# Key tiles of at most 64 columns, heads in pairs, and output units begun during the second softmax, in a two-layer hybrid step

## The diff under test

The key projections of the latent attention write two heads side by side, on partitions 0 to 63 and 64 to 127 of banks 4 and 5, in place of four banks; TensorE's wait for the copy of the queries moves behind them. The window scores alternate between the two key heads. The causal products come in two halves (`i` = 1, then 0), each key tile has at most 64 columns, and the zeroing on GpSimd is gone. VectorE copies the first half of them before it divides softmax 0. The recurrence outputs use one bank for each direction, so that they are copied and added in one instruction each. Output unit 0 (blocks 4 to 7) is moved ahead of the second transposes of probabilities, and blocks 4 to 7 of output unit 1 stand around the latent values.

```diff
--- before.py
+++ after.py
@@ -75,8 +75,9 @@
 ADA = KB
 NSP = 3 * DEPTH
 N_OUT = D // 256
-OUT_BANK = (2, 3, 4, 1, 6, 0, 2, 3)
-OF_BANK = (2, 3, 4, 1)
+OUT_BANK = (4, 1, 2, 3, 6, 0, 4, 1)
+OF_BANK = (2, 3)
+KEY_TILES = (((0, 32),), ((0, 64),), ((0, 64), (64, 32)), ((0, 64), (64, 64)))
 AT_BANK = ((6, 7), (0, 1))
 ADA_BANK = 7
 ADA_IN = ((1, 2, 3), (4, 5))
@@ -399,8 +400,8 @@
                 kvout_copied=1,
                 mk_done=1, mk_copied=1, qrot_done=1, qrot_used=1, kr_ready=1,
                 scores=2, negmax=2, exps=2, probs=2, p_turned=2, p_copied=2, pv_done=2, pv_copied=2,
-                kr_zeroed=1, keys_zeroed=1, attn_zeroed=1, diffs=1, decays=1, recur_ready=1, kd_turned=1, kd_copied=1, st_done=1, st_copied=1,
-                at_done=1, at_masked=1, of_done=2, of_copied=1, o_sq=1, o_mean=1, o_rstd=1, o_ready=1,
+                kr_zeroed=1, attn_zeroed=1, diffs=1, decays=1, recur_ready=1, kd_turned=1, kd_copied=1, st_done=1, st_copied=1,
+                at_done=2, at_masked=1, of_done=2, of_copied=1, o_sq=1, o_mean=1, o_rstd=1, o_ready=1,
                 out_half=N_OUT, mix_added=KB,
                 route_sums=1, route_copied=1, route_done=1, route_exp=1, mask_ready=1, ranks_done=1, gates_ready=1,
                 h_turned=1, hhi_done=1, h_split=1, ssilu=1, shid=1,
@@ -552,10 +553,6 @@
 
                 wait(pool, "moe_added", l, 0)
                 pool.memset(krT[0:NOPE], 0.0).then_inc(S["kr_zeroed"][0], 1)
-
-                wait(pool, "h_ready", l, KB)
-                wait(pool, "h_ready_lat", l, KB)
-                pool.memset(K23[:, 0, :, 3 * CK:], 0.0).then_inc(S["keys_zeroed"][0], 1)
 
                 wait(pool, "recur_ready", l, 1)
                 wait(pool, "flip_copied", l, 1)
@@ -793,10 +790,10 @@
                 mm(ps[0:HQ, 3, 256:384], C["swap_m"][0:HQ, 0:HQ], krT[:, 1, :], start=True, stop=True)\
                     .then_inc(S["krot_done"][0], 1)
 
-                wait(pe, "mq_copied", l, 1)
                 tr(ps[:, 4, 384:384 + HQ], krT[:, 0, :], HQ)
-                for h, bank in enumerate((4, 5, 0, 1)):
-                    m = mm(ps[0:NOPE, bank, 0:3 * T], wkv[:, h, 0:NOPE], ckvT[:].rearrange("p n t -> p (n t)"),
+                for h in range(MH):
+                    r = 64 * (h % 2)
+                    m = mm(ps[r:r + NOPE, 4 + h // 2, 0:3 * T], wkv[:, h, 0:NOPE], ckvT[:].rearrange("p n t -> p (n t)"),
                            start=True, stop=True)
                 m.then_inc(S["mk_done"][0], 1)
 
@@ -806,6 +803,7 @@
                         m = mm(ps[:, 6, cb * TT:(cb + 1) * TT], C[m_], F1[:, cb, h].rearrange("p g t -> p (g t)"),
                                start=(h == 0), stop=(h == 1))
                 m.then_inc(S["fn2_done"][0], 1)
+                wait(pe, "mq_copied", l, 1)
                 mm(ps[0:HQ, 7, :].rearrange("p (h t) -> p h t", h=MH), C["swap_m"][0:HQ, 0:HQ], qT[:, :, T:TT], start=True, stop=True)\
                     .then_inc(S["qrot_done"][0], 1)
 
@@ -839,13 +837,15 @@
                 wait(pe, "mv_copied", l, 1)
                 wait(pe, "kvout_copied", l, 1)
                 wait(pe, "krot_used", l, 1)
-                for h in range(SH):
-                    r, c = h // 2, h % 2
-                    q = u2(U_SQ)[64 * r:64 * r + 64, c, :]
-                    k = u2(U_SK)[64 * r:64 * r + 64, 0, :]
-                    score(ps[:, 4 + r, c * T:(c + 1) * T], q[:, 0:T], k[:, 0:T])
-                    score(ps[:, 2 + r, c * TT:c * TT + T], q[:, T:TT], k[:, T:TT])
-                    m = score(ps[:, 2 + r, c * TT + T:(c + 1) * TT], q[:, T:TT], kcT[64 * r:64 * r + 64, :])
+                sq = [[u2(U_SQ)[64 * r:64 * r + 64, c, :] for c in range(2)] for r in range(2)]
+                sk_ = [u2(U_SK)[64 * r:64 * r + 64, 0, :] for r in range(2)]
+                for c in range(2):
+                    for r in range(2):
+                        score(ps[:, 2 + r, c * TT:c * TT + T], sq[r][c][:, T:TT], sk_[r][:, T:TT])
+                    for r in range(2):
+                        score(ps[:, 2 + r, c * TT + T:(c + 1) * TT], sq[r][c][:, T:TT], kcT[64 * r:64 * r + 64, :])
+                    for r in range(2):
+                        m = score(ps[:, 4 + r, c * T:(c + 1) * T], sq[r][c][:, 0:T], sk_[r][:, 0:T])
                 m.then_inc(S["scores"][0], 1)
 
                 wait(pe, "fn2_copied", l, 1)
@@ -855,18 +855,18 @@
                                start=(cb == 0), stop=(cb == 1))
                 m.then_inc(S["fn3_done"][0], 1)
 
-                wait(pe, "keys_zeroed", l, 1)
                 wait(pe, "qrot_used", l, 1)
-                wait(pe, "fn3_copied", l, 1)
-                for j in range(NCK):
-
-                    w = (j + 1) * CK if j < 2 else P
-                    for n in range(8):
-                        for r in range(2):
-                            m = mm(ps[0:w, AT_BANK[r][n // 4], (n % 4) * T + j * CK:(n % 4) * T + (j + 1) * CK],
-                                   Kt[j][64 * r:64 * r + 64, n, 0:w], Qt[64 * r:64 * r + 64, n, j * CK:(j + 1) * CK],
-                                   start=True, stop=True)
-                m.then_inc(S["at_done"][0], 1)
+                for i in (1, 0):
+                    if i == 0:
+                        wait(pe, "fn3_copied", l, 1)
+                    for j in range(NCK):
+                        for n in range(4 * i, 4 * i + 4):
+                            for s_, w in KEY_TILES[j]:
+                                for r in range(2):
+                                    m = mm(ps[s_:s_ + w, AT_BANK[r][i], (n % 4) * T + j * CK:(n % 4) * T + (j + 1) * CK],
+                                           Kt[j][64 * r:64 * r + 64, n, s_:s_ + w], Qt[64 * r:64 * r + 64, n, j * CK:(j + 1) * CK],
+                                           start=True, stop=True)
+                    m.then_inc(S["at_done"][0], 1)
 
                 transpose_probs(0)
 
@@ -887,7 +887,7 @@
                 values(0, swa_v)
 
                 def of_out(d, q, g, r):
-                    return ps[64 * r:64 * r + 64, OF_BANK[2 * d + r], (q * NG + g) * T:(q * NG + g + 1) * T]
+                    return ps[64 * r:64 * r + 64, OF_BANK[d], (q * NG + g) * T:(q * NG + g + 1) * T]
 
                 for q in range(HP):
                     for d in range(2):
@@ -904,12 +904,6 @@
                                        start=False, stop=(q == HP - 1 and g == NG - 1), skip_group_check=True)
                     m.then_inc(S["of_done"][0], 1)
 
-                transpose_probs(1)
-
-                wait(pe, "o_sq", l, 1)
-                mm(B(1), C["mean_h"], Qt[:, 0:4, :].rearrange("p n t -> p (n t)"), start=True, stop=True)\
-                    .then_inc(S["o_mean"][0], 1)
-
                 def project(j, h, blocks):
 
                     w = slot(UNIT_AT["out", l, j]).rearrange("p (b n) -> p b n", b=KB)
@@ -919,22 +913,33 @@
                     return m
 
                 unit_full(pe, UNIT_AT["out", l, 0])
+                wait(pe, "at_masked", l, 1)
+                wait(pe, "pv_copied", l, 1)
                 project(0, 0, (4, 5, 6, 7))
                 project(0, 1, (4, 5, 6, 7))
 
+                transpose_probs(1)
+
+                wait(pe, "o_sq", l, 1)
+                mm(B(3), C["mean_h"], Qt[:, 0:4, :].rearrange("p n t -> p (n t)"), start=True, stop=True)\
+                    .then_inc(S["o_mean"][0], 1)
+                unit_full(pe, UNIT_AT["out", l, 1])
+                wait(pe, "of_copied", l, 1)
+                project(1, 0, (4, 5, 6, 7))
+
                 values(1, lambda h, c: vM[:, (1, 2, 0)[c], h * MV:(h + 1) * MV])
+                wait(pe, "o_rstd", l, 1)
+                project(1, 1, (4, 5, 6, 7))
 
                 for j in range(N_OUT):
-                    if j > 0:
+                    if j > 1:
                         unit_full(pe, UNIT_AT["out", l, j])
-                    if j == 2:
-                        wait(pe, "p_copied", l, 2)
                     for h in range(2):
                         if j == 3:
                             wait(pe, "mix_added", l, h + 1)
-                        if j > 0:
+                        if j > 1:
                             project(j, h, (4, 5, 6, 7))
-                        else:
+                        if j == 0:
                             wait(pe, "pv_copied", l, 2)
                             wait(pe, "o_ready", l, 1)
                         m = project(j, h, (0, 1, 2, 3))
@@ -1275,8 +1280,9 @@
                 copy(o_ckv[:], ps[:, 3, 384:512], "mv_copied")
                 wait(act, "mk_done", l, 1)
                 copy(o_kr[:], ps[:, 4, 384 + NOPE:384 + NOPE + ROPE], "kvout_copied")
-                for h, bank in enumerate((4, 5, 0, 1)):
-                    c = copy(kT[0:NOPE, h].rearrange("p n t -> p (n t)"), ps[0:NOPE, bank, 0:3 * T])
+                for h in range(MH):
+                    r = 64 * (h % 2)
```

(35 more changed lines are left out.)

## What the kernel has to compute

```python
def trunk_layer(x, cvec, P, l, lb, ropes, cache):
    ...
    o_mla, n_mla = mla_mixer(u_mla, ...)        # softmax attention, 4 heads of 64 + 32
    o_hg, n_hg = hgrn_mixer(u_hg, ...)          # gated recurrence, both directions, chunks of 32
    o_fn = fourier_mixer(u_fn, P['fn_w'][l])
    o_swa, n_swa = swa_mixer(u_swa, ...)        # softmax attention with sinks, 4 heads, 2 key heads
    mix = jnp.einsum('btk,kd->btd', jnp.concatenate([o_mla, o_hg, o_fn, o_swa], axis=-1), P['w_out'][l])
    x = x + g1 * mix
    ...                                         # norm, 64 experts, top 6

def hgrn2_chunk_scan(q, k, v, logf, s0):
    ...
    G = jnp.cumsum(r(logf).astype(jnp.float32), axis=-2)
    mask = jnp.tril(jnp.ones((C, C), dtype=bool))
    decay = jnp.exp(jnp.where(mask[:, :, None], G[..., :, None, :] - G[..., None, :, :], -jnp.inf))
    A = jnp.einsum('nbhtsd,nbhsd->nbhts', qc[..., :, None, :] * decay, kc)
    ...
    o = o_intra + o_inter
```

## Baseline

| | before |
|---|---|
| time, median of 3 (range) | 1514.52 us (1512.78 to 1517.49) |
| the profiled execution: its own time, its span | 1514.39 us, 1512.6 us |
| TensorE matmul busy, share of the span | 1436.5 us, 95% |
| VectorE, ScalarE, GpSimd busy | 27%, 20%, 3% |
| mean granted TensorE clock | 0.979 |
| chain that ended last, TensorE's share | 92% |
| chain that ended last, DMA's share | 3% |
| expert up and gate matmuls (L1080), share of that chain | 29% |
| output projection matmuls (L917), share of that chain | 4% |

### Profiler output for the unedited kernel

How to read it: one execution, slowest core, us unless ns; L and a number is a source line. 1 busy time by engine, 2 the same in 40 slices (tenths; PEclk the granted TensorE clock), 3 DMA queues, 4 the chain that set the end, 5 groups by cost and what they waited for, 6 DMA issues and landing times.

```text
span 1512.6 us, 24939 instructions
## 1 busy us (share of the span) xinstructions
PE 1436.5 (95%) x10171; PEld 997.1 (66%) x10171; DVE 401.9 (27%) x782; ACT 303.0 (20%) x567; POOL 42.9 (3%) x79
## 2 busy tenths in 40 slices
PE   5999899999999799999989999999999979999996
PEld 2666778666666466666667678766666656666664
DVE  1231433222222022222234132522222212222223
ACT  2232420111111011111134141211111111111112
POOL 2100003000000000000000100000000000000000
PEclk9999999999999899999999989999999999999999
DMA  9999035999999599999979802389999987999991
GB/s 364 389 402 332 3 112 187 388 420 422 422 420 409 208 384 415 423 421 422 416 269 324 284 28 84 111 324 418 422 422 417 422 324 299 414 422 419 422 421 73
DMA packets 104067, 501.98 MB, mean 332 GB/s; under 512 B 8780, under 2 KB 46032, under 8 KB 48720
## 3 DMA queue, kind: packets, MB, share of 16 engines
q1 hardware_dynamic: 101488, 496.38, 81.8%
q0 software_dynamic: 2528, 4.88, 1.0%
HBM read 499.49 MB, written 1.74 MB: 331 GB/s over the span
## 4 chain that ended last, share of the span: by engine, by line
PE 92%; DMA 3%; ACT 2%; DVE 1%; issue 1%; SPq 0%; POOL 0%; DVEq 0%; ACTq 0%
PE ps L1080 29%; PE ps L1107 15%; PE ps L1002 9%; PE ps L1009 8%; PE ps L714 4%; PE ps L917 4%; PE ps L594 4%; PE ps L724 3%; PE ps L604 2%; PE ps L977 2%; DMA ring<-in_w_in 1%; PE ps L1044 1%; DMA ring<-in_w_ada 1%; PE ps L1061 1%; PE ps L758 1%
## 5 line engine op out<-in xcount | busy, mean ns | idle before, releaser
L1080 PE MATMUL ps<-ring,hslots 128*64 128x256 f32 x4096 | 453.1, 379 | 8.3 <-issue 5.9
L1080 PEld LDWEIGHTS ps<-ring,hslots 128*64 128x64 f32 x4096 | 297.5, 137 | 178.7 <-issue 43.6
L1107 PE MATMUL ps<-ring,hidT 128*64 128x512 f32 x1024 | 233.8, 598 | 0.0
L1002 PE MATMUL ps<-sel,h_hi 128*128 128x256 f32 x544 | 147.8, 306 | 0.0
L1107 PEld LDWEIGHTS ps<-ring,hidT 128*64 128x64 f32 x1024 | 67.8, 136 | 118.2 <-issue 109.6
L1002 PE MATMUL ps<-sel,h_lo 128*128 128x256 f32 x544 | 135.3, 282 | 0.0
L1009 PE MATMUL ps<-slotT,y_hi 128*128 128x256 f32 x528 | 130.0, 284 | 5.1 <-DVE y_lo L1738 5.1
L1009 PE MATMUL ps<-slotT,y_lo 128*128 128x256 f32 x528 | 130.0, 284 | 0.0
L1738 DVE SCALAR_TENSOR_TENSOR y_lo<-ps,gslot,y_hi 128x1024 fp32r<-128x1024 f32 x64 | 82.2, 1284 | 176.3 <-ACT y_hi L1364 176.3
L1002 PEld LDWEIGHTS ps<-sel,h_hi 128*128 128x128 f32 x544 | 103.1, 190 | 24.7 <-issue 24.6
L1722 DVE TENSOR_TENSOR hid<-ps,silu_g 128x256 f32<-128x256 f32 x64 | 27.2, 425 | 344.8 <-ACT silu_g L1353 344.8
(11 more groups left out here) (321 smaller groups left out, 1244.8 us busy)
## 6 DMA issues: line engine op xcount, KB each, us to landing
ring<-in_moe_w_gate SPq DMA_DIRECT2D x128, 1024.0 KB, 7.8
ring<-in_moe_w_up SPq DMA_DIRECT2D x128, 1024.0 KB, 9.5
ring<-in_moe_w_down SPq DMA_DIRECT2D x128, 1024.0 KB, 11.1
ring<-in_w_ada SPq DMA_DIRECT2D x48, 1024.0 KB, 11.8
ring<-in_w_in SPq DMA_DIRECT2D x18, 1024.0 KB, 10.5
ring<-in_w_out SPq DMA_DIRECT2D x8, 1024.0 KB, 10.1
ring<-in_sh_w_gate SPq DMA_DIRECT2D x2, 1024.0 KB, 9.8
ring<-in_sh_w_up SPq DMA_DIRECT2D x2, 1024.0 KB, 11.6
```

Of the source, the lines that this page charges most:

```text
L1002: m = mm(o, part[:, g, b * P:(b + 1) * P], sel01[:, buf, g, :], start=(n == 0), stop=(n == 3))
L1080: m = mm(ps[64 * e:64 * e + 64, 5, h * DE:(h + 1) * DE], hslots[:, buf, b, at:at + SLOTS], w[:, b, :], start=(b == 0), stop=(b == KB - 1))
L1107: m = mm(ps[64 * e:64 * e + 64, 6 + c, :], hidT[:, f, 64 * e:64 * e + 64], w[:, f, c * 512:(c + 1) * 512], start=(f == 0), stop=(f == 1))
```

## Measured

The kernel now needs 1.2% less time.

The changed kernel took 1496.26 us in the median (1495.08 to 1497.86) against 1513.76 us for the kernel before in the same runs: a ratio of 0.9881 with a 95% interval of 0.986 to 0.9901, so 17.5 us or 1.2% faster. The forecast was 1500.5 us with a range of 1495.5 to 1507.

What follows compares the result with a forecast made beforehand. TensorE and a VectorE-ScalarE chain take turns setting the pace. 2 x 1.9 + 2.4 + 2 x 3.4 = 13.0 us, plus an estimated 1 us from the clock, gave 1500.5 us, range 1495.5 to 1507.

Steps and rivals of the forecast that it cites:

- 3.4 us a layer: Behind the second softmax, output unit 0 fills TensorE's 3.09 us idle and half of unit 1 covers 0.69 us: 3.4 us a layer.
- The clock term: Second transposes, without the idle gap before them, may run at full clock: an estimated 1 us more in all.
- The first softmax 1.9 us sooner: Both layers: paired key projections need about 1.4 us less, VectorE's 0.53 us wait for window scores goes; softmax ends 1.9 us sooner.
- The further 2.4 us in layer 1: Layer 1's first softmax: key tiles in the new order are through before it, ending TensorE's lateness, some 2.4 us more.
- Key tiles: Causal products: the number of key tile loads rises but their columns fall by a tenth, near nothing in time.
- the 2 us forecast: New TensorE idle ahead of the first transposes, about 2 us; it may cost some of the clock gain.
- The forecast's rival: Both layers' whole stretch: doubled small matmuls and new idle halve the clock, costing over 13 us; 1518 us, chance of slower 0.02.

## Looking back

### Why the time fell by 17.5 us, and where the prediction was off

**The main cause is that output matmuls now run while TensorE used to wait for the second softmax.** With the output matmuls put back behind the second transposes (those of the latent attention's probabilities), and all else as changed, the kernel took 1505.3 us to the changed kernel's 1496.3 us, and the stretches from key projections to router took 10.8 us more. With only the output matmuls moved, the kernel before went from 1514.0 to 1503.8 us. Of the 10.8 us, 7.6 are idle time: 3.09 us ahead of the second transposes and 0.69 us ahead of the output matmuls that need the latent values, in each layer. The forecast priced this at 3.4 us a layer; the idle that went was 3.78 us in both. The remainder is the clock: 2.8 us in the second transposes and the mean product behind them, and 0.5 us in the output matmuls that follow in layer 1.

**The clock term was mis-sized.** The forecast gave 1 us in both layers together to second transposes that might run at full clock. From the kernel before to the changed one it was 1.61 and 1.74 us, 3.35 us in all: the transposes of layer 0 ran at a granted clock of 0.50 behind the idle gap and at 1.00 without it. That the empty gap is the cause shows in a kernel that fills it with a computation whose result is thrown away: against the same kernel with the gap empty the transposes went from 2.62 and 1.66 us to 1.31 us in both layers with no useful work moved, and the two stretches became 2.35 us shorter. The total did not (1507.6 us to 1505.3 us, with overlapping intervals), as other stretches were longer. All eight profiles agree on the gap: in the three kernels that have it (the one before, the one with the output matmuls put back, the one with only the key projections and window scores paired) the second transposes ran at half clock wholly or in part and took 1.66 to 2.62 us, in both layers, six times of six; in the five kernels without it they took 1.31 us, ten times of ten. The Trainium skill's page "TensorE: Matmul & The Clock Gate", in the section "Why this matters for your kernels", advises against idle gaps of TensorE between bursts of matmuls; the gap of 3.09 us and the clock behind it agree. The gain was 17.5 us where the forecast added up 14.0 us; 2.35 of these 3.5 us are this term.

**The first softmax 1.9 us sooner: right.** Paired key projections and window scores brought the first transposes of layer 0 from 16.60 to 14.70 us behind the start of the key projections. 1.28 us of it is the key projections themselves (2.72 to 1.44 us); the rest is the scores, which are now done when VectorE gets to their maximum, so that its wait of 0.53 us is gone. The two edits (and the place of TensorE's wait for the copy of the queries) were only ever run together. With them put back the first transposes stood at 16.98 and 16.81 us, and the stretches were 3.9 us longer. The Trainium skill's page "TensorEngine Tiling (Array Packing)", in "Key Properties", says that different tiles of the array can run matmuls in parallel; the halved key projections agree.

**The further 2.4 us in layer 1: right in size (2.25 us), partly by luck, and wrong in its ground.** In the kernel before, TensorE was late for layer 1's first softmax, and the step that failed is that the new order of the causal products would be what ends this. There the clock fell to half while the 128-column key tiles ran, and they took 6.43 us. With only the output matmuls moved, which come later in the layer, the same tiles in the old order took 3.76 us at full clock and the first transposes came as early as in layer 0, at 16.60 us. With only the key projections and window scores paired, tiles and order as before, they came at 14.70 us. So the lateness was a fall of the clock that struck while the tiles ran, and an earlier start is enough to escape it: the clock fell about 13 us behind the start of the key projections in the kernel before, in the changed one and in the one with only the pairs, but the causal products began at 10.8, 7.7 and 8.5 us (and with only the output matmuls moved the clock fell at about 16 us). The forecast read the lateness from one profile as a property of the stretch. Whether the change of the program moved that fall, or whether it moves from one execution to the next, one profile of each kernel doesn't tell; thirteen executions of the kernel before lay between 1511.2 and 1517.7 us, with mean granted clocks between 0.975 and 0.982.

**Key tiles: nearly nothing, and the estimate of their work was on the wrong side.** The forecast counted a tenth fewer columns. The causal products of layer 0 take 6.27 us with narrow tiles (155.58 to 161.85 us) and took 5.49 us before; a half of them at full clock takes 3.10 us narrow and 2.86 us wide. It didn't matter, as they end 0.74 us ahead of the softmax. With the tiles alone put back to 128 columns the kernel took 1497.7 us, not told apart from 1496.3 us. The longer work also left less idle ahead of the first transposes than the 2 us forecast (0.74 and 0.17 us).

**What the parts sum to.** Alone, on the kernel before, the output matmuls gave 10.3 us (7.3 to 12.3 by the interval) and the pairing of key projections and window scores 3.0 us (1.8 to 5.6); all together 17.5 us (15.0 to 21.2). The remainder of 4.2 us is hardly clear of this noise, and the profiles show no gain from an interplay of the parts: in them the stretches from key projections to router became 12.55 us shorter with the output matmuls alone and 4.44 us with the pairing alone, 16.99 us together, and 16.74 us with the whole change. That these agree is partly luck too, as in either kernel layer 1's first transposes were on time, and the half clock struck the wide tiles of layer 0 and made its first transposes 1.0 and 1.2 us late. The early half of the causal copies, the start of half the causal products without the wait of 0.78 us for a copy by ScalarE, and the recurrence outputs in two banks were not run by themselves; no run shows a gain from them.

**The forecast's rival**, that the many small matmuls and the idle ahead of the first transposes bring the clock to half over the whole stretch, did not come: the changed kernel's clock was at half for some us around the first transposes, as before, and back at 1.00 from 167 us on in layer 0 and from 887 us on in layer 1, the second transposes included.

### What to carry to other kernels

Where an engine idles in front of a wait of some microseconds, look behind the wait for work whose inputs are ready; it is worth the gap, and on TensorE also what the gap did to the clock of what follows. Price the whole of the idle time as long as TensorE has no idle left behind it, even where the moved work is somewhat longer than the gap. Price the second part, the clock, from the profile's own rows, by a stretch that has the same instructions at both clocks. And before a local slowness is credited to the code in it, look at the granted clock of that stretch: here the same tiles took 6.43 us in one kernel and 3.76 us in another, so a term read from one profile can vanish with no edit to its code.

### What the runs showed of the hardware

- Splitting weights of 128 columns over two tiles gained nothing for matmuls with a moving side of 32 columns, and cost 0.34 us a half: 32 instructions with 64x128 weights began within 1.90 us (59 ns each), 64 with at most 64 columns within 2.24 us (35 ns each), though four different quarters of the array took turns. Pairing did pay where the moving side is long: eight instructions of 384 columns went from 2.72 to 1.44 us.
- Half-clock stretches moved about among kernels whose code is the same there. From the router of layer 1 to the end, all eight profiles have the same work and one of two lengths: 564.2 to 564.5 us (the kernel before, the changed one, and those with the output matmuls put back, the wide tiles put back, and the pairs alone) or 567.0 to 567.2 us (the kernel with discarded work in the gap, the one with the pairs put back, and the one with only the output matmuls moved), the longer with a second fall of the clock around the overflow experts. What decides between the two is open, and each kernel has one profile. Two to three microseconds of a total can come from there whatever a variant does.
